# Two more Strassen pairs a layer in the feed-forward blocks of a decoder trunk, with fewer classic tiles ahead of them

### What is the reference?

```python
def swiglu(h, w_gate_up, w_down):
    g, u = jnp.split(h @ w_gate_up, 2, axis=-1)
    return (jax.nn.silu(g) * u) @ w_down
...
x = x + swiglu(rmsnorm(x, ffn_norm[i]), ffn_w_gate_up[i], ffn_w_down[i])
```

### What does the change do?

Part 0 of each layer has 4 classic tiles and 4 pairs instead of 6 and 2. The lists of `first_tiles` on ScalarE and VectorE are written anew for this: the `scaled` operations come earlier, `pair_sums` of pair 1 moves out of `first_tiles` to the start of the pair loop. In the last pair of every part, the split of the third down block (`down_high`, `down_low` with k = 2) comes earlier: on ScalarE from behind the snap of S3 to ahead of snap 0, on VectorE from behind the pair's middle sums to ahead of them.

```diff
--- before.py
+++ after.py
@@ -40,9 +40,9 @@
 HIDDEN_TILES = 22
 PARTS = (8, 7, 7)
 TILES_AT = (0, 8, 15)
-FIRST_TILES = 6
-PAIRS = (2, 7, 7)
-PAIRS_AT = (0, 2, 9)
+FIRST_TILES = 4
+PAIRS = (4, 7, 7)
+PAIRS_AT = (0, 4, 11)
 LAYER_PAIRS = sum(PAIRS)
 H = 256
 BW = 1024
@@ -765,37 +765,29 @@
                 split(up + 4, (up + 4) % RING)
                 root(n)
                 activated(0)
+                high(0)
                 split(up + 5, (up + 5) % RING)
-                high(0)
                 activated(1)
                 split(up + 6, (up + 6) % RING)
                 high(1)
                 low_tokens(0)
                 split(up + 7, (up + 7) % RING)
+                activated(2)
+                low_tokens(1)
                 nc.scalar.activation(b11_hi[:, :, :], b32[:, 0, :, :], ACT.Copy).then_inc(b_hi_ready, 1)
-                activated(2)
-                split(up + 8, (up + 8) % RING)
-                low_tokens(1)
+                pair_high(l, 0, 0, 0)
                 high(2)
                 low_tokens(2)
-                split(up + 9, (up + 9) % RING)
                 low_tokens(3)
                 nc.scalar.activation(b22_hi[:, :, :], b32[:, 2, :, :], ACT.Copy).then_inc(b_hi_ready, 1)
+                pair_high(l, 0, 0, 1)
                 activated(3)
-                split(up + 10, (up + 10) % RING)
-                split(up + 11, (up + 11) % RING)
+                pair_high(l, 0, 0, 2)
                 high(3)
-                activated(4)
-                pair_high(l, 0, 0, 0)
-                pair_high(l, 0, 0, 1)
-                high(4)
-                activated(5)
-                pair_high(l, 0, 0, 2)
                 pair_high(l, 0, 0, 3)
                 act.wait_ge(block_done, up + 2 * FIRST_TILES)
                 for k in range(2):
                     nc.scalar.activation(b21_hi[k], b32[:, 1, 2 * k:2 * k + 2, :], ACT.Copy).then_inc(b_hi_ready, 1)
-                high(5)
 
             def ffn(l):
                 n = norm_of_ffn(l)
@@ -836,10 +828,10 @@
                         snap(q, 1, S2_DONE)
                         if ahead:
                             pair_high(l, p, j + 1, 3)
+                        else:
+                            down_high(l, p, 2)
                         snap(q, 0, A11_DONE, c21_ready)
                         snap(q, 3, S3_DONE, c22_ready)
-                        if not ahead:
-                            down_high(l, p, 2)
                         act.wait_ge(product_done, 7 * q + A12_DONE)
                         act.wait_ge(hid_lo_ready, t0 + j)
                         nc.scalar.activation(act_t[:, 0:H], bank[4][:, 0:H], ACT.Silu).then_inc(half_silu, 1)
@@ -1289,57 +1281,43 @@
                 norm(n)
                 dve.wait_ge(row_ready, n + 1)
                 gate(0)
-                scaled(0)
-                scaled(1)
+                for k in range(2):
+                    scaled(k)
                 linear(0)
+                for k in range(2, MT):
+                    scaled(k)
+                low(0)
                 split(up + 5, (up + 5) % RING)
-                low(0)
                 gate(1)
-                scaled(2)
-                scaled(3)
+                split(up + 6, (up + 6) % RING)
                 linear(1)
-                split(up + 6, (up + 6) % RING)
                 low(1)
-                for k in range(4, MT):
-                    scaled(k)
+                token_low(0)
                 split(up + 7, (up + 7) % RING)
-                dve.wait_ge(t_ready, 4 * l + 1)
+                gate(2)
+                pair_sums(l, 0, 0)
+                token_low(1)
                 dve.wait_ge(b_hi_ready, 4 * l + 1)
                 nc.vector.tensor_tensor(b_lo[:, 0, :, :], b32[:, 0, :, :], f32(b11_hi[:, :, :]), ALU.subtract
                                         ).then_inc(b_lo_ready, 1)
-                gate(2)
-                token_low(0)
-                split(up + 8, (up + 8) % RING)
-                pair_sums(l, 0, 0)
                 linear(2)
+                pair_low(l, 0, 0, 0)
                 low(2)
-                split(up + 9, (up + 9) % RING)
                 token_low(2)
-                token_low(1)
                 token_low(3)
                 dve.wait_ge(b_hi_ready, 4 * l + 2)
                 nc.vector.tensor_tensor(b_lo[:, 2, :, :], b32[:, 2, :, :], f32(b22_hi[:, :, :]), ALU.subtract
                                         ).then_inc(b_lo_ready, 1)
+                pair_low(l, 0, 0, 1)
                 gate(3)
-                split(up + 10, (up + 10) % RING)
-                split(up + 11, (up + 11) % RING)
+                pair_low(l, 0, 0, 2)
                 linear(3)
+                pair_low(l, 0, 0, 3)
                 low(3)
-                gate(4)
-                pair_low(l, 0, 0, 0)
-                linear(4)
-                pair_low(l, 0, 0, 1)
-                low(4)
-                pair_sums(l, 0, 1)
-                gate(5)
-                pair_low(l, 0, 0, 2)
-                pair_low(l, 0, 0, 3)
                 for k in range(2):
                     dve.wait_ge(b_hi_ready, 4 * l + 3 + k)
                     nc.vector.tensor_tensor(b_lo[:, 1, 2 * k:2 * k + 2, :], b32[:, 1, 2 * k:2 * k + 2, :],
                                             f32(b21_hi[k]), ALU.subtract).then_inc(b_lo_ready, 1)
-                linear(5)
-                low(5)
 
             def ffn(l):
                 n = norm_of_ffn(l)
@@ -1369,6 +1347,8 @@
                                                 f32(hid_hi[:, tiles - count + j, :]), ALU.subtract
                                                 ).then_inc(hid_lo_ready, 1)
 
+                    if p == 0:
+                        pair_sums(l, p, 1)
                     for j in range(count):
                         q = pair_at(l, p, j)
                         ahead = j + 1 < count
@@ -1381,7 +1361,7 @@
                         for c in range(1, 4):
                             if ahead:
                                 pair_low(l, p, j + 1, c)
-                            elif c < 3:
+                            else:
                                 down_low(l, p, c - 1)
                         dve.wait_ge(snapped, 4 * q + 3)
                         if j:
@@ -1395,8 +1375,6 @@
                                                 ).then_inc(c12_ready, 1)
                         if j + 2 < count:
                             pair_sums(l, p, j + 2)
-                        if not ahead:
-                            down_low(l, p, 2)
                         dve.wait_ge(snapped, 4 * q + 4)
                         nc.vector.tensor_tensor(lin[:, 2, :], lin[:, 2, :], part_sums[:, 3, :], ALU.add
                                                 ).then_inc(c22_ready, 1)
```

### What did one profiled run look like?

One profiled execution on the slowest core, in us unless ns is written; L12 is line 12 of the kernel. 1 busy time (PEld: TensorE's weight loads), 2 busy tenths in 40 slices (PEclk: granted clock), 3 DMA queues, 4 the chain that ended last, 5 costly groups with the idle time before them and its releaser, 6 DMA issues.

```text
span 2380.1 us, 36898 instructions
## 1 busy us (share of the span) xinstructions
PE 2334.7 (98%) x14072; PEld 2079.2 (87%) x14072; DVE 1691.5 (71%) x2711; ACT 1108.0 (47%) x1856; POOL 360.2 (15%) x321
## 2 busy tenths in 40 slices
PE   9999999999999998999999989999999999999998
PEld 7899987899988887899988779999889998789897
DVE  8667768586965777687787867687756676858593
ACT  6267834344543434353533334454426783335363
POOL 2211142000040140000123200003421114200003
PEclk9999999999999999999999999999999999999999
DMA  4810022233323232233233232333370003233322
GB/s 164 225 46 1 2 86 83 89 107 107 107 89 106 89 106 98 83 114 99 98 96 103 93 98 97 107 107 98 113 214 28 2 1 106 62 107 107 105 91 89
DMA packets 64681, 221.52 MB, mean 93 GB/s; under 512 B 7680, under 2 KB 7808, under 8 KB 64512
## 3 DMA queue, kind: packets, MB, share of 16 engines
q1 hardware_dynamic: 58320, 208.59, 27.2%
q0 software_dynamic: 5184, 8.40, 1.7%
q10 hardware_dynamic: 1008, 2.21, 0.3%
HBM read 208.68 MB, written 2.10 MB: 89 GB/s over the span
## 4 chain that ended last, share of the span: by engine, by line
PE 84%; DVE 10%; issue 2%; ACT 2%; DMA 1%; POOL 1%; SPq 0%; DVEq 0%; ACTq 0%
PE bank L1863 81%; PE bank L2188 3%; DVE w_lo L1138 2%; DVE mix_lo L1264 1%; DVE tmp L1278 1%; DVE w_lo L1240 1%; POOL t L631 1%; DVE b L1255 1%; DVE s L1228 1%; DVE tmp L1275 1%; DMA raw<-stream 1%; DVE work L1180 1%; ACT w_hi L678 1%; DVE tmp L1270 1%; DVE hid_lo L1283 0%
## 5 line engine op out<-in xcount | busy, mean ns | idle before, releaser
L1138 DVE TENSOR_TENSOR w_lo<-raw,w_hi 128x1024 fp32r<-128x1024 f32 x241 | 319.8, 1334 | 125.9 <-ACT w_hi L678 125.9
L678 ACT ACTIVATE w_hi<-raw 128x1024 fp32r<-128x1024 f32 x244 | 256.4, 1053 | 300.0 <-DMA raw<-stream 206.3
L1863 PE MATMUL bank<-xs_hi,w_hi 128*128 128x512 f32 (+2 forms) x840 | 329.0, 392 | 16.2 <-DVE w_lo L1138 15.6
L1863 PE MATMUL bank<-xs_lo,w_hi 128*128 128x512 f32 (+2 forms) x840 | 322.2, 384 | 0.0
L1863 PE MATMUL bank<-xs_hi,w_lo 128*128 128x512 f32 (+1 forms) x824 | 316.0, 384 | 0.0
L1205 DVE TENSOR_TENSOR x<-bank,x 128x512 f32<-128x512 f32 (+1 forms) x128 | 88.5, 691 | 277.3 <-PE bank L1863 277.3
L1863 PE MATMUL bank<-hid_hi,w_hi 128*128 128x512 f32 x720 | 280.2, 389 | 0.0
L1863 PE MATMUL bank<-hid_lo,w_hi 128*128 128x512 f32 x720 | 280.2, 389 | 0.0
L1863 PE MATMUL bank<-hid_hi,w_lo 128*128 128x512 f32 x720 | 280.1, 389 | 0.0
L1863 PE MATMUL bank<-mix_hi,w_hi 128*128 128x256 f32 (+1 forms) x704 | 229.0, 325 | 0.5 <-DVE xs_lo L1240 0.5
L1863 PE MATMUL bank<-mix_lo,w_hi 128*128 128x256 f32 (+1 forms) x704 | 227.5, 323 | 0.0
(11 more groups left out here) (283 smaller groups left out, 5612.2 us busy)
## 6 DMA issues: line engine op xcount, KB each, us to landing
raw<-stream SPq DMA_DIRECT2D x243, 512.0 KB, 3.5
raw_b<-pairs SPq DMA_DIRECT2D x72, 512.0 KB, 4.7
raw_a<-pairs SPq DMA_DIRECT2D x56, 512.0 KB, 4.5
w_f<-stream SPq DMA_DIRECT2D x18, 512.0 KB, 3.8
hid_hi<-mix_hi POOLq DMA_DIRECT2D x32, 128.0 KB, 4.1
hid_lo<-mix_hi POOLq DMA_DIRECT2D x32, 128.0 KB, 3.6
out<-big SPq DMA_DIRECT2D x8, 256.0 KB, 2.8
x<-x_in ACTq DMA_DIRECT2D x4, 256.0 KB, 6.9
```

The lines of the kernel that those rows point to most:

```text
L678: nc.scalar.activation(w_hi[:, slot, :], raw[:, k, :], ACT.Copy).then_inc(w_hi_ready, 1)
L1138: nc.vector.tensor_tensor(w_lo[:, slot, :], raw[:, k, :], f32(w_hi[:, slot, :]), ALU.subtract).then_inc(w_lo_ready, counted(b))
L1863: return nc.tensor.matmul(out_, w, v, start=start, stop=stop, skip_group_check=onto)
```

### How long did it take before?

| | |
|---|---|
| median of 3 runs | 2381.96 us (2380.87 to 2383.74) |
| the profiled execution | 2381.96 us |
| its span | 2380.1 us |
| mean granted clock of TensorE | 0.995 |
| busy: TensorE, VectorE, ScalarE, GpSimd | 98%, 71%, 47%, 15% |
| DMA over the span | 93 GB/s |

### Did it help?

Run time went up by 2.3%.

The changed kernel takes 2437.32 us (median of 4 runs, 2434.83 to 2438.87), the kernel before 2381.41 us beside it: a ratio of 1.023 (95% interval 1.0215 to 1.025), +56 us where +42 was forecast, inside the range.

The account below looks back on a forecast made before the run. TensorE, busy for 98% of the span, was taken to bound the kernel. Part 0 at +7.1 us a layer (+28.4) and the last pairs of parts 1 and 2 (+13.6) gave +42: 2424 us, range 2399 to 2446.

Parts of the forecast that it names:

- forecast branch: Main case: late start of part 0 plus a stall in each of twelve last pairs, 2424 us, chance 0.54.
- Part 1, fewer matmul columns: Two classic tiles a layer become pairs: 0.80 us less TensorE work per tile, eight tiles, -6.4 us.
- Part 2, 1.7 us for each last pair: Last pair of every part: ScalarE's early down_high 2 waits for its load, delaying snap 0 and a12; twelve times, +20.4 us.
- Rival D: Each last pair's stall also lowers the clock for some 3.4 us: up to +20 us, 2444, chance 0.15.
- Part 3, the start: Start of part 0: VectorE's late preparation holds s4 until 414.7; 19.1 us lost a layer.
- The half clock that I counted at 2.5: First pair of part 0, after s4: half clock plus s3's wait for the snap of S2, together 2.5 us.
- What VectorE loses to the sums: Start of part 0: GpSimd's four token sums block VectorE by 5.8 us of 9.6; before, this fell into slack.
- Why s4 waited before: First pair, kernel before: s4's 3.36 us wait read as its snap standing behind pair 1's pair_high on ScalarE.
- The sum: Part 0 at +7.1 us a layer, +28.4, and parts 1 and 2 at 8 x 1.7 = 13.6: +42 us.
- Rival A: Start of part 0: the lock costs VectorE nothing, sums slip into its waits; loss 13.5 instead of 19.1, 2402 us, chance 0.15.
- Rival B: Last pairs: down block 2's load is there in time, or a12 isn't held; +20.4 us gone, 2403 us, chance 0.06.
- Rival C: Start of part 0: the new order lets VectorE keep up, s4 before 407; faster, 2360 us, chance 0.07.

### Why was the prediction right, and where it was off?

- **Direction and place.** Right. The forecast branch happened: stalls at up+5, at pair 0's chunks, at s4 and at a12 of the twelve last pairs, and the work of the pairs at 10.08 us ((443.38 - 423.22)/2).
- **Part 1, fewer matmul columns.** Right: a pair without a stall takes 10.08 us in the changed kernel too, so the -6.4 us is in the sum, and the losses outweigh it.
- **Part 2, 1.7 us for each last pair.** The mechanism is shown (only ScalarE's half matters). The waits are 1.60 to 2.47 us, mean 1.80. A last pair costs 1.95 us in parts 1 and 2 and 3.2 in part 0, as the half clock follows there in three layers of four: 452.58 to 456.81 is 4.23 us for two products of 1.44. Rival D, which put that spell behind all twelve, came true in part 0 and, in parts 1 and 2, for some last pairs of some other kernels' executions. Mis-sized: 1.7 x 12 = 20.4 forecast, 4 x 3.2 + 8 x 1.95 = 28.4 measured in the profiled execution.
- **Part 3, the start.** s4 was put 65.3 us after the first up block (414.7 - 349.44), measured 66.7. The loss up to the second pair was put at 19.1 us, measured 74.2 - 54.4 = 19.8 in the mean (54.4 is 8 blocks, the norm and one pair). The half clock that I counted at 2.5 with the snap of S2 was 423.22 - 415.56 - 5.76 = 1.9 (four products of 1.44 are 5.76). So s4 came later than forecast and the rest of the pair lost less, and the two errors partly cancel: that the loss at the start is within 0.7 us is in part luck.
- **What VectorE loses to the sums.** 5.8 us were put into the start, and taking the sums out moves s4 by 6.6 us. But the reasoning beside it, that before they fell into a slack stretch, was wrong: there they cost 7.0 us of part 0, here 6.9. They explain how late each kernel's start is and none of the difference between the two. With the sums out of both kernels, s4 still comes 60.1 - 48.6 = 11.5 us after its place without stalls here and some 3.3 us in the kernel before (73.7 against 0.8 + 12 x 5.44 + 4.3 = 70.4). What is left is VectorE's and ScalarE's preparation of the first pairs: by the prediction's own count only 9.6 us of splits, gates and linears leave VectorE's queue, while the stretch that covers it is shorter by four blocks, 22 us. That VectorE's late work sets the start is shown, as s4 moved with it twice (token sums out, pair sums earlier). How the rest divides is read from the timelines and is not shown by a run: none changed the number of classic tiles and kept the order of the queues, so the share of the new order isn't known.
- **Why s4 waited before.** I read the 3.36 us as the same order of ScalarE, and that step failed: with the snaps first, s4 comes 80.9 us after the first up block as before, since the snap waits for the last classic tile's `hid_lo`. In the changed kernel the order did hold s4, for 3.4 us, but 2 of them are lost again by the end of the same pair, mostly ahead of a12. The forecast's s4 time was taken from the end of `pair_sums(1)`, so this misreading is not in the sum.
- **The sum.** 28.4 + 13.6 = 42 forecast; 37.1 + 15.6 = 52.7 in the spans. Of the 10.7 between, 8.0 are the last pairs and 2.8 the start (4 x 0.7), within rounding. The median is 3 us above the profiled execution; half-clock spells that vary from run to run, as the ones above, would make such a difference, but which runs had them isn't shown.

Rival A is refuted: the sums do cost VectorE time, as taking them out shows. Rival B too, as each of the twelve loads was late. Rival C needed s4 before 407 on before's time; it came at 349.44 + 66.7 = 416.1.

### What carries over to other kernels?

Before an instruction is moved ahead in an in-order queue, ask whether its input is there at the new place, and what is queued behind it that others need: here a copy that waited for a load stood ahead of one that TensorE needed, and each time TensorE lost 1.6 to 2.5 us. When work with long preparation is moved forward, add up the preparing engine's queue and compare its length with the work that is left to cover it; changing its order may only move the wait (the snaps first: 3.4 us won at s4, 2 lost by the end of the pair) or shorten it (the pair sums earlier: 2 us at the start of part 0), so follow what comes next in the queue. Taking away what blocks it (the token sums out) shortened it most, by 6.9 us of part 0. A helper engine is no help if it holds up the one it relieves: four sums of 2.4 us on GpSimd cost more than the same four at 1.13 us on VectorE.

### What did the runs show of the hardware that was not expected?

- A single TensorE stall of 1.8 us in dense work was followed by half clock in three of four layers in part 0, and in parts 1 and 2 in none of eight in that execution, but in one of eight with VectorE's split alone back and in four of eight with the token sums out, with the snaps first and with the pair sums earlier. A last pair with such a stall took 1.9 us more than one without, or some 3.4. Differences of a few us between kernels that have these stalls are of the size of such spells.
- GpSimd's operations do not only hold VectorE's, they are held too. Beside six VectorE operations in a row (6.20 us, and 4.06 us beside a fill) the GpSimd sum at 371.63 took 2.84 us instead of 2.4. Of the six, the fourth alone took longer: 2.88 us, where the other five took 0.74 each.
